# Reading the moving operand of a matmul with its high and low halves interleaved by 2 or by 16 columns

## The edit

In the down projection of the second layer the moving operand of the 512-column matmul is read in another order: 2 high columns, 2 low columns, 2 high columns and so on for even output tiles, and in runs of 16 for odd ones. The activations in SBUF stay where they are; only the access pattern of the read differs. The bank is filled in the order of the read, so that high and low sums lie interleaved in it. The matmul with the low weight still reads its 256 high columns in their order, and now writes them to every second group of 2 or 16 columns. VectorE's two additions read the bank in the same groups. All other matmuls, among them the down projection of the first layer, stay as they are.

```diff
+GRAINS = (2, 16)
...
+        def halves_of(x, grain):
+
+            if grain is None:
+                return x.rearrange("p (a t) -> p a t", a=2)
+            return x.rearrange("p (g a e) -> p a g e", a=2, e=grain)
+
+        def pe_tile(p, b0, n, i, j0, q, q_i, blocks, x2, ready, step=None, grain=None):
 
             bank = acc[q % 2]
+            low = bank[:, L:] if grain is None else halves_of(bank[:, :], grain)[:, 1]
+
+            def moved(k):
+                x = x2(k)
+                if grain is None:
+                    return x[:, :, :], x[:, 0, :]
+                x = x.rearrange("p a (g e) -> p g a e", e=grain)
+                return x, x[:, :, 0, :]
...
                     if k == 0:
-                        TE.matmul(bank[:, :], hi[:, s, w], x2(k)[:, :, :], start=True, stop=False)
-                        last = TE.matmul(bank[:, L:], lo[:, s, w], x2(k)[:, 0, :], start=False, stop=False)
+                        TE.matmul(bank[:, :], hi[:, s, w], moved(k)[0], start=True, stop=False)
+                        last = TE.matmul(low, lo[:, s, w], moved(k)[1], start=False, stop=False)
                     else:
-                        TE.matmul(bank[:, L:], lo[:, s, w], x2(k)[:, 0, :], start=False, stop=False)
-                        last = TE.matmul(bank[:, :], hi[:, s, w], x2(k)[:, :, :], start=False,
+                        TE.matmul(low, lo[:, s, w], moved(k)[1], start=False, stop=False)
+                        last = TE.matmul(bank[:, :], hi[:, s, w], moved(k)[0], start=False,
                                          stop=k == total - 1)
...
+            def split_residual_tile(i, m, q0, used):
+
+                v.wait_ge(block_used, used)
+                x = halves_of(acc[(q0 + m) % 2][:, :], GRAINS[m])
+                o = h[:, 2 * i + m, :].rearrange("p (g e) -> p g e", e=GRAINS[m])
+                chain(V.tensor_tensor(o, x[:, 0], o, ADD))
+                V.tensor_tensor(o, x[:, 1], o, ADD).then_inc(tile_read, 1)
...
                             dve_split(v, b_dn + LEAD_DN, 12, i, js[m])
-                            residual_tile(i, m, q_dn, b_dn + 6 * m + 6 + 12 * i)
+                            split_residual_tile(i, m, q_dn, b_dn + 6 * m + 6 + 12 * i)
...
                     pe_tile(p, b_dn, 12, i, 6 * m, q_dn + m, 2 * i, DOWN_BLOCKS, down_at[layer],
-                            lambda k: p.wait_ge(al_new, layer * FT + k))
+                            lambda k: p.wait_ge(al_new, layer * FT + k), grain=GRAINS[m] if layer == 1 else None)
```

More of the change, by code:

```diff
@@ L363, in dve_split @@
                                 SUB).then_inc(lo_done, 1)
-        def pe_tile(p, b0, n, i, j0, q, q_i, blocks, x2, ready, step=None):
-            bank = acc[q % 2]
+        def halves_of(x, grain):
[3 more added lines that the diff above has]
+        def pe_tile(p, b0, n, i, j0, q, q_i, blocks, x2, ready, step=None, grain=None):
+            bank = acc[q % 2]
+            low = bank[:, L:] if grain is None else halves_of(bank[:, :], grain)[:, 1]
[5 more added lines that the diff above has]
+                return x, x[:, :, 0, :]
             if q >= 2 or not isinstance(q_i, int):
```

## The program it belongs to

```python
for layer in range(DEPTH):                       # DEPTH = 2, sequence 256, D = 2048
    ...                                          # mixer, added to h
    h = h + conv_ffn(rmsnorm(h, norm_ffn[layer]), ffn_w_up[layer], ..., ffn_w_down[layer])
return rmsnorm(h, norm_final)

def conv_ffn(h, w_up, conv_w, conv_b, w_down):   # w_down: 5504 x 2048
    a = causal_dwconv(h @ w_up, conv_w, conv_b)
    gate, val = jnp.split(a, 2, axis=-1)
    return (jax.nn.silu(gate) * val) @ w_down
```

## The kernel as it stood

| what | value |
|---|---|
| time, median of 2 runs | 2051.9 us (2050.03 to 2053.77) |
| span of the profiled execution | 2048.3 us |
| TensorE busy | 2005.6 us, 98% |
| TensorE weight loads busy | 1756.7 us, 86% |
| VectorE busy | 1588.5 us, 78% |
| ScalarE busy | 1127.4 us, 55% |
| GpSimd busy | 571.4 us, 28% |
| TensorE in the chain that ended last | 86% |
| read from memory | 377.02 MB, 193 GB/s over the span with what is written |

### One profiled run, no edit

How to read it: one execution, slowest core, us unless ns; L and a number is a source line. 1 busy time by engine, 2 the same in 40 slices (tenths; PEclk the granted TensorE clock), 3 DMA queues, 4 the chain that set the end, 5 groups by cost and what they waited for, 6 DMA issues and landing times.

```text
span 2048.3 us, 40430 instructions
## 1 busy us (share of the span) xinstructions
PE 2005.6 (98%) x12936; PEld 1756.7 (86%) x12936; DVE 1588.5 (78%) x2216; ACT 1127.4 (55%) x1654; POOL 571.4 (28%) x723
## 2 busy tenths in 40 slices
PE   7999999999999999999999889999999999999997
PEld 6888888888888888888888788888888888888886
DVE  7977678988888888878888797788888888865554
ACT  6644455456665665655555445665566655644443
POOL 8999013940000000027666682100000000011110
PEclk9999999999999999999999999999999999999998
DMA  7455435556666555557778995555555555566664
GB/s 237 164 185 167 142 124 181 188 186 210 210 211 208 186 189 189 186 168 234 240 228 237 294 266 180 194 195 189 190 188 191 184 189 189 182 187 189 191 186 130
DMA packets 147446, 398.71 MB, mean 195 GB/s; under 512 B 23344, under 2 KB 48560, under 8 KB 147392
## 3 DMA queue, kind: packets, MB, share of 16 engines
q1 hardware_dynamic: 126752, 379.30, 57.9%
q10 hardware_dynamic: 20640, 18.75, 2.8%
HBM read 377.02 MB, written 18.87 MB: 193 GB/s over the span
## 4 chain that ended last, share of the span: by engine, by line
PE 86%; POOL 7%; DVE 3%; ACT 1%; issue 1%; DMA 1%; ACTq 0%; DVEq 0%; SPq 0%; POOLq 0%
PE bank L384 49%; PE bank L383 25%; PE bank L380 3%; PE bank L381 1%; PE bank L2028 1%; PE bank L2030 1%; PE bank L2029 1%; DVE lo L362 1%; PE bank L2058 1%; POOL ut L930 1%; POOL nt L708 0%; POOL nt L706 0%; POOL tab L930 0%; POOL nt L709 0%; POOL nt L710 0%
## 5 line engine op out<-in xcount | busy, mean ns | idle before, releaser
L362 DVE TENSOR_TENSOR lo<-raw,hi 128x1024 fp32r<-128x1024 f32 x698 | 891.5, 1283 | 195.5 <-ACT hi L355 182.3
L355 ACT ACTIVATE hi<-raw 128x1024 fp32r<-128x1024 f32 x698 | 734.0, 1057 | 403.9 <-PE bank L384 335.8
L384 PE MATMUL bank<-aa,hi 128*128 128x512 f32 x2558 | 894.9, 392 | 0.0
L384 PE MATMUL bank<-xx,hi 128*128 128x512 f32 x2236 | 783.8, 392 | 0.0
L383 PE MATMUL bank<-aa,lo 128*128 128x256 f32 x2558 | 715.6, 280 | 0.0
L383 PE MATMUL bank<-xx,lo 128*128 128x256 f32 x2236 | 626.4, 280 | 1.2 <-DVE lo L362 0.6
L384 PEld LDWEIGHTS bank<-aa,hi 128*128 128x128 f32 x2558 | 480.1, 188 | 101.1
L384 PEld LDWEIGHTS bank<-xx,hi 128*128 128x128 f32 x2236 | 419.5, 188 | 87.4
L383 PEld LDWEIGHTS bank<-aa,lo 128*128 128x128 f32 x2558 | 481.4, 188 | 6.2 <-DVE lo L362 0.3
L383 PEld LDWEIGHTS bank<-xx,lo 128*128 128x128 f32 x2236 | 421.1, 188 | 8.3 <-DVE lo L362 1.3
L393 ACT ACTIVATE lowt<-bank 128x256 f32<-128x256 f32 x212 | 80.9, 382 | 215.5 <-PE bank L384 208.6
(11 more groups left out here) (371 smaller groups left out, 1914.1 us busy)
## 6 DMA issues: line engine op xcount, KB each, us to landing
raw<-in_up SPq DMA_DIRECT2D x344, 512.0 KB, 3.3
raw<-in_down SPq DMA_DIRECT2D x160, 448.0 KB, 3.7
raw<-in_w_in SPq DMA_DIRECT2D x98, 512.0 KB, 3.6
raw<-in_w_out SPq DMA_DIRECT2D x32, 512.0 KB, 3.4
raw<-in_down SPq DMA_DIRECT2D x32, 512.0 KB, 4.4
raw<-in_glu SPq DMA_DIRECT2D x32, 512.0 KB, 4.2
s_c<-cp ACTq DMA_DIRECT2D x16, 256.0 KB, 3.2
s_p<-ut ACTq DMA_DIRECT2D x32, 128.0 KB, 5.3
```

Source lines behind the costliest of these rows:

```text
L355: A.activation(hi[:, s, :], raw[:, s, :], ACT.Copy).then_inc(hi_done, 1)
L362: V.tensor_tensor(lo[:, s, :], raw[:, s, :], hi[:, s, :].bitcast(f32), SUB).then_inc(lo_done, 1)
L384: last = TE.matmul(bank[:, :], hi[:, s, w], x2(k)[:, :, :], start=False, stop=k == total - 1)
```

## Timing with the edit

Run time went up by 2.1%.

| | before | after |
|---|---|---|
| time, median of 2 runs | 2051.9 us | 2094.74 us (2093.88 to 2095.59) |
| ratio, 95% interval | | 1.021 (1.0191 to 1.0229) |
| span of the profiled execution | 2048.3 us | 2093.5 us |

The account below looks back on a forecast made before the run. TensorE was taken to bound the stretch; to 2051.9 us the prediction added 4 us, a middle between 10.6 us and nothing for grain 2, with grain 16 free, giving 2056 us, range 2036 to 2090.

Parts of the forecast that it names:

- TensorE bounds the stretch: Down projection of the second layer: TensorE busy throughout both windows at clock 1.00, VectorE at 56%, DMA engines at 65%.
- only its rate of columns matters: Projection, 688 matmul pairs, about 239 us: the change removes no column, acting only through TensorE's rate of reading and writing columns.
- a visit to 16 bytes that costs: 512-column matmul's read in runs of 2: twice as many visits, each 1.03 ns, 256 taking 264 ns instead of 233.
- about half rate: Strided 64-column matmul L2243: finding one element per 16 bytes leaves 132 ns against 65 for adjacent columns.
- the visit that costs in full: Even tiles' 512-column matmuls: 31 ns more each, 8 tiles x 43, 10.6 us in all.
- the visit that hides behind the array: Even tiles' 512-column matmuls: visits hidden behind the array add nothing.
- grain 16 costs nothing: Odd tiles, read in runs of 16 columns: whole 16-byte groups are kept, so no added time.
- writes of the 256-column matmul at half rate: Even tiles' 256-column writes alone break: 41 us more, 2093 us; slower by over 2% had chance 0.13.
- the 512-column matmuls with runs of 2 at half rate: Even tiles: groups of two break the stream outright, 79 us more, 2131 us; slower by over 2% had chance 0.13.
- the mixing of high and low values might lift the rate: All 688 pairs: 2.2 columns per ns rises towards 2.4 GHz, 20 us off, 2031 us; faster by over 2%: 0.02.

## Afterwards

### Why the prediction was wrong

**The cause.** The kernel went from 2051.9 to 2094.74 us because the read of the moving operand costs time whenever it goes on to other aligned 16 bytes. In the even tiles it now does so after every 2 columns of 4 bytes, and then those visits take longer than an unbroken read of the same 512 columns. With the order of the change in the read alone a tile took 19.89 us, with its gaps in the write alone 14.92 us, against 14.91 us before the change. With 256 runs of 2 that never leave their 16 bytes it took 14.92 us, with 256 runs of 2 that do 19.06 us. With the same runs of 4 it took 15.48 us when they began on 16 bytes and 19.48 us when they began 8 bytes later. Runs of 2 make 256 visits of a 512-column matmul where an unbroken read makes 128, and from its start to the next start it takes 337 ns where it took 229: 8 tiles x 43 x 108 ns = 37 us of the 42.8 us. The 256-column matmul takes 126 ns to the next start where it took 118, which is 3 us more. With the runs of 2 replaced by runs of 16 the kernel took 2058.67 us, 36 us less.

The Trainium skill, in "SBUF — State Buffer", section "Specifications (TRN2)", gives 16-byte lines and says that two hits in a line are needed for full bandwidth. The 16 bytes are what the runs show. That two hits are enough they do not: two columns of 4 bytes in each visit ran at 337 / 229 = 1.47 times the time of four.

**That TensorE bounds the stretch and that only its rate of columns matters** was right. It stayed busy throughout at a granted clock of 1.00, and the busy times of VectorE, ScalarE and GpSimd did not grow.

**The mechanism, a visit to 16 bytes that costs,** was right; the experiments show it, but the row that it was taken from does not. **Its size was wrong, and this is the step that failed:** 1.03 ns for a visit, hence 264 ns instead of 233, 31 ns more for a 512-column matmul and 10.6 us in all. Measured are 337 ns instead of 229, 108 ns more, 337 / 256 = 1.32 ns for a visit, and 37 to 40 us in all. The 0.29 ns between the two prices weigh so much because an unbroken read already takes 229 ns, and only what the visits take beyond it is seen: a price 28% higher made the added time three and a half times as long.

The estimate compared the mean durations of two matmuls of 64 columns elsewhere in the kernel, 292 ns for one that reads every fourth column and 225 ns for one that reads adjacent ones, took 160 ns off each for the way through the array, and divided what was left of the first by 64 visits and 2 passes. The two do not differ in the stride alone: the first has weights of 128 x 128, the second of 128 x 32. Other rows of the same trace have 128 x 128 weights and adjacent columns:

```profile
L2052 PE MATMUL bank<-xk 128*128 128x128 f32 x8 | 1.1, 274 | 0.0
L2101 PE MATMUL bank<-vals,at 128*128 128x256 f32 x8 | 2.4, 379 | 0.0
```

Twice the columns, unbroken, took 274 ns, only 18 less than the 64 strided ones; "about half rate" is not to be read from that. Nor does the time from start to start help: the records of the strided matmul start 116 ns apart, and those of a matmul of a single column with 128 x 128 weights (L419) start 112 ns apart. The division by 2 passes is not shown to be an error. The trace has two records for each matmul of this type (8 for the 4 of the strided line), and those of 256 adjacent columns (L2101) start 216 ns apart, where the 256-column matmul of the projection takes 118 ns, so one record seems to hold two passes. That 1.03 came as near to 1.32 as it did is luck.

**The second failure was to cut the term again.** The forecast named two cases, the visit that costs in full (10.6 us) and the visit that hides behind the array (0 us), and took 4 us between them, a result that neither case gives. The full 10.6 us would still have been 32 us short.

**That grain 16 costs nothing** (the runs of 16 in the odd tiles) was wrong by a small term: 10 ns a 512-column matmul, 8 x 0.51 = 4.1 us. Why is open.

**One named way to a slower kernel, writes of the 256-column matmul at half rate,** gave 2093 us, almost the measured 2094.74, and is nevertheless false: with the writes alone broken into 2 columns and gaps of 2 the tile took 14.92 us, against 14.91 before the change. The Trainium skill has, in "SBUF — State Buffer", section "Door 1: The DMA port swizzle", a box by which PSUM has 8-byte lines and any pattern that is not contiguous slows a matmul significantly; the write of 2 columns of 4 bytes with gaps of 2 does not bear that out here, though each of its runs fills 8 bytes, and a write that fills only part of them was not tried. The other named way, the 512-column matmuls with runs of 2 at half rate, 79 us, had the right matmul and twice the size.

**That the mixing of high and low values might lift the rate** towards the granted clock (20 us less) did not happen in any order that was tried: no tile of any run was shorter than 14.91 us.

### What to carry to other kernels

Count, for the moving operand of a matmul, how many times the read enters another aligned 16 bytes, not how many runs or how far apart they are. Four columns of 4 bytes in each visit are nearly as good as an unbroken read (15.63 against 14.91 us for a tile), two are not (19.90), and a start that is 8 bytes off turns the first into the second (15.48 to 19.48). This was measured for activations and weights in fp32r; other types were not tried. When an estimate of a rate is wanted from a profile, take the time from one start to the next of matmuls that run back to back, and not a duration less a latency, and compare rows whose weights and type are the same; and when two mechanisms give nearly the measured time, a kernel with one of them in the even tiles and the other in the odd ones tells them apart in one run.

### What the runs showed of the hardware that was not expected

- A read of 512 columns in the order third, fourth, first, second of each 16 bytes costs nothing: 14.92 us a tile, with 256 jumps.
- Every order whose runs kept whole 16 bytes but were not one ascending sweep cost about 10 to 13 ns for a 512-column matmul, hardly depending on their length: a tile took 15.63 us with runs of 4 over 1,024 bytes and 15.48 over 992, 15.47 with runs of 8, 15.42 with 16, and 15.41 with runs of 16 over 256 bytes or read twice in place. Why is open.
- Runs of 2 over 1,024 bytes cost more than over 32 bytes, 337 against 319 ns. With 1,024 bytes the first 7 pairs of a tile ran at 322 ns on average and those from the tenth on at 341; with 32 bytes there was no such step, 319 ns throughout, nor with the runs of 4 that began 8 bytes off, 324 ns. The step falls where the activations pass from buffer `aa` to `xx` after 8 pairs, but the last 19 pairs read `aa` again and stay at 341. This was seen, not explained.
- VectorE's reads of the bank in groups of 2 or 16 cost nothing: 424 to 425 ns (median) an addition before and after.
- An unbroken read runs at 512 / 229 = 2.2 columns for each ns at a granted clock of 2.4 GHz. No order made it faster.
